# Expert weight loads of a decoder layer, asked for in another order on SyncE's queue

**Trace summary.** The page is one execution under the profiler, slowest core; times in us unless marked ns, Lnnn a source line. Parts: engine busy times, 40 slices in busy tenths (PEclk is TensorE's granted clock), DMA queues, the critical chain, the costliest instruction groups (busy, mean ns, idle before and its releaser), DMA issues. The chain is left out here.

```text
span 1451.3 us, 25096 instructions
## 1 busy us (share of the span) xinstructions
PE 1125.6 (78%) x8927; PEld 829.4 (57%) x8927; DVE 570.2 (39%) x1607; ACT 387.0 (27%) x863; POOL 203.6 (14%) x329
## 2 busy tenths in 40 slices
PE   6899995386798689898989858978677866666690
PEld 4799994243655477777767626977575322222230
DVE  3733346536377123344443416465256111001115
ACT  1300004411277134333444320125224100000012
POOL 2000000000200525544335000000000110111103
PEclk9999998556599689999999857999898888888895
DMA  6244433500740977769888342304272676777615
GB/s 187 43 88 87 123 102 110 177 1 14 256 155 1 204 177 197 205 179 225 214 209 221 109 133 51 88 28 175 88 280 86 241 293 254 297 287 292 273 54 191
DMA packets 179382, 231.97 MB, mean 160 GB/s; under 512 B 75992, under 2 KB 148680, under 8 KB 169880
## 3 DMA queue, kind: packets, MB, share of 16 engines
q1 hardware_dynamic: 155032, 175.32, 38.9%
q0 software_dynamic: 20128, 53.28, 12.2%
q10 hardware_dynamic: 4128, 2.10, 0.8%
HBM read 239.99 MB, written 30.98 MB: 187 GB/s over the span
## 5 line engine op out<-in xcount | busy, mean ns | idle before, releaser
L2815 PE MATMUL bank<-wgu,memtok 128*64 128x512 f32 x384 | 126.6, 638 | 81.6 <-issue 79.8
L2815 PEld LDWEIGHTS bank<-wgu,memtok 128*64 128x64 f32 x384 | 41.1, 147 | 162.8 <-issue 162.8
L1408 POOL DMA_DIRECT2D rawc<-in_cache_nsa_kv x128 | 75.2, 588 | 152.1 <-PE bank L1839 132.4
L273 PE MATMUL bank<-h_high,w_low 128*128 128x272 f32 x384 | 81.1, 293 | 5.3 <-DVE h_low L389 2.9
L1714 DVE COPY ZTs<-bank 128x512 f32<-128x512 f32 x64 | 44.1, 690 | 100.0 <-PE bank L1767 100.0
L3035 DVE COPY yT<-bank 128x256 f32<-128x256 f32 x16 | 6.8, 424 | 194.6 <-PE bank L2826 194.6
L273 PE MATMUL bank<-h_low,w_high 128*128 128x272 f32 x384 | 80.6, 291 | 0.0
L273 PE MATMUL bank<-h_high,w_high 128*128 128x272 f32 x384 | 79.9, 290 | 0.0
L2815 PE MATMUL bank<-xn_tok,memtok 128*64 128x512 f32 x128 | 68.2, 694 | 0.0
L1408 POOL DMA_DIRECT2D ring<-in_cache_nsa_kv x112 | 65.7, 587 | 14.3 <-issue 7.4
L273 PE MATMUL bank<-n_high,w_low 128*128 128x272 f32 x256 | 56.0, 301 | 14.7 <-DVE n_low L389 8.1
(11 more groups left out here) (580 smaller groups left out, 2287.6 us busy)
## 6 DMA issues: line engine op xcount, KB each, us to landing
kv<-in_cache_nsa_kv SPq DMA_DIRECT2D x256, 128.0 KB, 4.0
wdn<-in_exp_w_down SPq DMA_DIRECT2D x32, 1024.0 KB, 4.9
wgu<-in_exp_w_gate SPq DMA_DIRECT2D x24, 1024.0 KB, 15.2
wgu<-in_exp_w_up SPq DMA_DIRECT2D x24, 1024.0 KB, 17.5
rawc<-in_cache_nsa_kv POOLq DMA_DIRECT2D x128, 128.0 KB, 3.7
ring<-in_cache_nsa_kv POOLq DMA_DIRECT2D x112, 128.0 KB, 5.6
ring<-in_w_in SPq DMA_DIRECT2D x44, 256.0 KB, 3.7
rows_dram<-zrow POOLq DMA_DIRECT2D x16, 512.0 KB, 14.4
```

Of the source, the lines that this page charges most:

```text
L273: mm = pe.matmul(out, a, c[:, at:at + out.shape[1]], start=start and m == 0, stop=stop and m == 2)
L1408: return eng.dma_start(dst[64 * half:64 * half + 64, :, :, :].rearrange("p a c n -> p a (c n)"), cache[bass.ds(page, 1), :, :, kinds, :].r ...
L2815: mm = pe.matmul(gemm_big[n % 2][half, :].rearrange("p (m f) -> p m f", m=2), XT[:, n % 2, k, half], w[j][:, :, k, :], start=(k == 0), sto ...
```

**Timings so far.**

| what | us |
|---|---|
| median of 3 runs | 1457.37 |
| lowest and highest of them | 1456.78, 1460.93 |
| the profiled execution | 1453.02 |
| its span, from its first to its last instruction | 1451.3 |
| TensorE busy in the span | 1125.6 |
| VectorE busy | 570.2 |
| ScalarE busy | 387.0 |
| GpSimd busy | 203.6 |

**Task.**

```python
def hier_moe(xn, p):
    ...
    comb = ((gw * gsel_1h)[:, :, None] * fine[:, None, :]).reshape(-1, N_EXPERTS)
    hg = jnp.einsum('nd,edf->nef', z, p['exp_w_gate'])
    hu = jnp.einsum('nd,edf->nef', z, p['exp_w_up'])
    h = jax.nn.silu(hg) * hu * comb[:, :, None].astype(z.dtype)
    return jnp.einsum('nef,efd->nd', h, p['exp_w_down']).reshape(shp)
```

**Change tried.** Only SyncE's block changes. The loop over single loads becomes a loop over pairs. For each n it waits until `gate_up(n-1)` is done and issues gate and up of both loads of pair n+1; then it waits until `down(n-2)` is done and issues both downs of pair n. The row of gains goes out behind load 3's down, ahead of load 4. Reading the table of the late slots has moved into the helper `filled`.

```diff
+                table = {}
+
+                def filled(sp, s):
+                    slot = LOADS[s]
+                    if slot < NE:
+                        return slot, None
+                    if not table:
+                        sp.wait_ge(late_ready, 1)
...
+                    return table["expert"][slot - NE], table["used"][slot - NE]
...
-                    for s, slot in enumerate(LOADS):
-                        if s < WR - 1:
-                            continue
...
-                        if s < WR:
-                            sp.wait_ge(xn_saved, 16 * NQ)
-                        else:
-                            sp.wait_ge(gu_mm, (s - WR) // 2 + 1)
-                        load_gate_up(sp, gate_up_at(s % WR), s % WR, e, cond)
-                        if s >= WR:
-                            sp.wait_ge(y_mm, (s - WR) // 2 + 1)
-                        load_down(sp, s % WR, e, cond)
-                        if s == WR:
-                            sp.wait_ge(tk_out, 4 * NQ)
-                            sp.dma_start(gain[:, :], I["final_norm"].rearrange("(a n) -> a n", a=1).to_broadcast([P, D]))\
-                                .then_inc(gain_here, 16)
+                    sp.wait_ge(xn_saved, 16 * NQ)
+                    load_gate_up(sp, gate_up_at(WR - 1), WR - 1, *filled(sp, WR - 1))
+                    load_down(sp, WR - 1, *filled(sp, WR - 1))
+                    sp.wait_ge(tk_out, 4 * NQ)
+                    sp.dma_start(gain[:, :], I["final_norm"].rearrange("(a n) -> a n", a=1).to_broadcast([P, D]))\
+                        .then_inc(gain_here, 16)
+                    for n in range(1, NPR):
+                        if n + 1 < NPR:
+                            sp.wait_ge(gu_mm, n)
+                            for s in (2 * n + 2, 2 * n + 3):
+                                load_gate_up(sp, gate_up_at(s % WR), s % WR, *filled(sp, s))
+                        if n >= 2:
+                            sp.wait_ge(y_mm, n - 1)
+                            for s in (2 * n, 2 * n + 1):
+                                load_down(sp, s % WR, *filled(sp, s))
```

More of the change, by code:

```diff
@@ L2672, in build @@
             with nc.Block() as block:
+                table = {}
[5 more added lines that the diff above has]
+                        sp.wait_ge(late_ready, 1)
+                        _, table["expert"] = nc.values_load_multi_w_load_instructions(
+                            late_i[0:1, 0, 0:NOV], engines=[mybir.EngineType.SP], min_val=0, max_val=NE - 1)
+                        _, table["used"] = nc.values_load_multi_w_load_instructions(
+                            late_i[0:1, 1, 0:NOV], engines=[mybir.EngineType.SP], min_val=0, max_val=1)
+                    return table["expert"][slot - NE], table["used"][slot - NE]
                 @block.sync
@@ L2678, in _ @@
                         sp.dma_start(xn_dram[P * q:P * q + rows_of[q], :], xn_tok[0:rows_of[q], q, :]).then_inc(xn_saved, 16)
-                    expert = None
-                    for s, slot in enumerate(LOADS):
-                        if s < WR - 1:
-                            continue
[L2683 to L2690, removed]
-                        if s < WR:
-                            sp.wait_ge(xn_saved, 16 * NQ)
-                        else:
-                            sp.wait_ge(gu_mm, (s - WR) // 2 + 1)
-                        load_gate_up(sp, gate_up_at(s % WR), s % WR, e, cond)
-                        if s >= WR:
-                            sp.wait_ge(y_mm, (s - WR) // 2 + 1)
-                        load_down(sp, s % WR, e, cond)
-                        if s == WR:
-                            sp.wait_ge(tk_out, 4 * NQ)
-                            sp.dma_start(gain[:, :], I["final_norm"].rearrange("(a n) -> a n", a=1).to_broadcast([P, D]))\
-                                .then_inc(gain_here, 16)
```

**Estimate beforehand.** Late requests for the second slot's gate and up made TensorE wait; after the change the transfers bind mildly. 1453.0 us less 85.5 is 1367.5, plus 4.4 for the median gives 1372, range 1361 to 1393.

**Outcome.** The edit saved 5.5% of the run time.

| | before | after |
|---|---|---|
| median of 4 runs (lowest to highest), us | 1457.07 (1454.77 to 1460.93) | 1375.89 (1373.83 to 1380.57) |
| the profiled execution | 1453.02 | 1375.67 |
| its span | 1451.3 | 1373.9 |

The ratio of after to before is 0.9445, with a 95% interval from 0.9413 to 0.9476. The forecast was 1372, in a range from 1361 to 1393.

A forecast was written before the change was run, and what follows sets the result against it.

The forecast's parts named there:

- the second slot's gate and up stand behind the wait for the down products: SyncE's order: gate and up of load 7 went out from 1167.23 us, their buffer being free 19 us earlier.
- the sum: The profiled 1453.0 us less the loop's gain of 85.5 gives 1367.5; 4.4 carried over for the median gives 1372.
- the start of gate_up(13) by the transfers' pace: Expert loop: 56.5 MB from 1148.2 at 405 GB/s take 139.5 us; with landing and allowance, start at 1291.
- the 2.3 us of landing and the 1 us of allowance: Added to the transfers' 139.5 us before gate_up(13): a transfer's fixed time, and the queue running dry in even pairs.
- TensorE's pace: Expert loop: a pair without a wait takes 12.01 us, so gate_up(13) could start at 1285.2 and gate_up(15) at 1309.2.
- The row of gains: Ahead of load 4: 0.52 MB, 1.3 us of transfer, into an empty queue; cost 0, at most 1.3 us.
- The downs: Expert loop: asked for behind the gates and ups, they still land before their use; cost 0, 2 us of cover.
- Rival 1: Expert loop: transfers that never pause keep a lower rate, 355 GB/s; gain 66.8 us, time 1391 us; chance 0.06.
- Rival 2: Odd pairs: remaining 2 us waits drop the clock, six gate_up cost 15.5 us more, 1388 us; chance 0.05.
- Rival 3: Odd pairs: the wait moves to the downs, up to 3 us at six pairs, 18 us, 1390 us; chance 0.04.
- rival 4: Expert loop: the scatter becomes the bound; landing after 45 us it would cost 59 us, 1516 us; chance 0.01.
- Rival 5: At gate_up: nothing happens, since it waits for something other than these weights; same time, 1457 us; chance 0.02.

The follow-up runs named there:

- Run 6: The kernel before, in its old order of requests, with a load table that spreads the likely used late slots evenly; 1470.02 us, ratio 1.0080.
- run 2: The change, but with the downs of a pair asked for ahead of the gates and ups of the next pair; 1414.07 us, ratio 0.9714.
- run 1: The kernel before, in its old order, with only the row of gains moved ahead of load 4; 1454.93 us, ratio 0.9997.
- run 5: The change with a table that puts four own slots first and spreads the likely used late slots evenly, same bytes; 1371.66 us, ratio 0.9406.
- runs 4: The change with a table that puts four experts' own slots first, so that even pairs become the heavy ones; 1387.49 us, ratio 0.9520.
- 9: The change with four experts' own slots first and the reading of the late slots' table moved ahead of the loop; 1374.28 us, ratio 0.9437.

**Why the prediction was right, and what was off.**

**The cause and the sum.** The step "the second slot's gate and up stand behind the wait for the down products" held. The wait of about 12 us at six odd pairs became 0 to 3.9 us, the 1.0 us waits at even pairs went, and gate_up came back to the full clock. Run 6 shows that the old order brings its wait of 9 to 12 us to any pair with a used second slot, run 2 that both steps of the new order count, run 1 that the row of gains does not. The gain was 77.4 us of span, where the sum had 85.5. That the median came within 4 us of the forecast is half luck: the sum gave 1367.5 for an execution like the profiled one, which took 1375.7, 8.2 more; but the 4.4 us by which the median of before stood over its profiled execution was carried over, and now the median stood only 0.2 over it.

**The term that was mis-sized** is the start of gate_up(13) by the transfers' pace: forecast 1291, measured 1299.9. From there to gate_up(15) it took 23.8 us, forecast 24. The transfers from 1148.4 to 1299.9 in the change:

```profile
DMA packets 10540, 60.39 MB, mean 399 GB/s; under 512 B 2369, under 2 KB 2369, under 8 KB 3979
...
q1 hardware_dynamic: 7364, 53.69, 86.5%
q0 software_dynamic: 3168, 6.60, 11.2%
```

The sum had 51.4 MB of weights and 5.1 MB of rows at 405 GB/s. The rows were 6.6 MB (+3.7 us), since twelve scatters and twelve gathers fell into that time and not ten of each, and since one of each moves 0.55 MB: the 0.51 of the sum spread the 12 gathers of that part over 15 pairs. The weights were 53.7 MB (+5.7 us), 2.3 more than stand in the queue up to pair 13's gates and ups. Nothing of it was left from load 4: from 1130 to 1148.4 SyncE's queue had moved the 5.77 MB of all that had been asked for (load 3, the row of gains, gate and up of load 4):

```profile
q1 hardware_dynamic: 864, 5.77, 79.9%
```

So the 2.3 MB are of transfers asked for later, the down of pair 12 and the gates and ups of pair 14. Some 0.9 MB is what moves in the 2.3 us of landing, which I had counted on their own; why more than that moved before gate_up(13) could start stays open. The rate was 399 instead of 405 (+2.2 us). With the 2.3 us of landing and the 1 us of allowance taken off, the three make 8.3 of the 8.9 us.

**TensorE's pace** was 11.79 us a pair, not 12.01: a gate_up that has not waited takes 6.87 us, and the row of 7.09 I took had a wait of 1.01 us ahead. That made the bound by TensorE earlier, but it was not the one that held.

**The row of gains** did not go into an empty queue, as the prediction has it: load 3's transfers were under way, and from its issue at 1133.41 to that of load 4 the DMA share was 0.99. It cost nothing all the same; gate_up(2) did not wait.

**The downs** cost nothing, as forecast: no wait for a down's transfer of more than 0.7 us is in TensorE's list, though the time from their issue to landing rose from 4.9 us to 16.5.

**The rivals.** Rival 1, a lower rate in a burst that never pauses, fell: 401 GB/s over 140 us. The figure of about 358 GB/s for a core, which the Trainium skill ("DMA: Bandwidth & Descriptors", Specifications) names, would have put the time at 1389; the windows do not agree with it. The page's row divides the 716 GB/s of a stack between two cores, and here one core runs. Rival 2, the clock at short waits, came true in part: of the five waits left one, of 2.34 us, was followed by a slow gate_up (8.78 us, granted clock 0.81), and those of 3.06, 3.89 and 3.91 were not. It cost 1.7 us against the 7.09 of the others. Rival 3 did not come: the waits stayed at gate_up. In rival 4 the scatter was to land late; it lands after 8.5 us, where it was 8.7. Rival 5, that nothing happens, fell with the result.

**What to carry to other kernels.**

When one queue's instruction stream fills several kinds of buffers, its requests have to stand in the order in which those buffers come free, since the latest wait ahead of a request sets its time; here two of six requests of a pair were 18 us late for that. Once the queue never pauses, count the bytes in front of each consumer, cumulated and not on average: with the same bytes, a table that spreads the heavy pairs evenly took the last 14 us of waits away, given that the table was read early. A slow step of the issuing engine, as reading registers, belongs in front of the loop, not in front of the request that needs it.

**What was not expected of the hardware.**

Reading the late slots' table (two loads and 32 registers) holds SyncE for about 10.8 us; in run 5 this was a gap between two requests, and moving it closed the gap to 0.3 us.

The clock after a short wait is not settled by the wait's length. Over the change and runs 4 and 9, twelve waits between 2.2 and 3.9 us are in the chains; three (2.34, 3.00 and 3.49 us) were followed by a slow gate_up (8.4 to 8.8 us), nine, among them the 3.91, by one of 7.09. After all eight waits of 5.1 to 6.4 us (runs 2, 4 and 5) it was slow, 8.5 to 10.1. What made the clock fall after those three, and why not after the others, stays open. A gate_up that follows its predecessor without any wait takes 6.87 us, one that waited and kept the clock 7.09, in every run.
